# Second layer's S5 preparation spread over more MLP chunks, and S5 copies moved ahead of one squared ReLU

### Which function is being tuned?

```python
def s5_mixer(u, a_re, a_im, log_dt, b_re, b_im, c_re, c_im, d, h0):
    lam = lax.complex(a_re, a_im)
    lam_dt = lam * jnp.exp(log_dt)[:, None]
    a_bar = jnp.exp(lam_dt)
    b_bar = ((a_bar - 1.0) / lam)[..., None] * lax.complex(b_re, b_im)
    bu = jnp.einsum('blgc,gpc->blgp', uf, b_bar)
    _, h = lax.associative_scan(_linear_combine, (a_seq, bu), axis=1)
...
for l in range(DEPTH):                        # DEPTH = 2
    h, ... = mixer_layer(h, ...)              # S5, SSD and retention branches
    hn = rmsnorm(h, p['norm2_w'])
    h = h + jnp.square(jax.nn.relu(hn @ w_mlp_up)) @ w_mlp_down     # D_FF = 4096
y = rmsnorm(h, final_norm_w)
```

### What does the change do?

TensorE's transposes of the four slices move from before chunks 13, 16, 19, 23 to before chunks 14, 18, 22, 25. ScalarE copies the transposes of C and of the states at n = 10 ahead of the squared ReLU of chunk 9 instead of behind it. VectorE's `powers`, done whole after chunk 8, is cut in four and done after chunks 7 to 10; `input_factors` moves from 9 to 11, and the sixteen slice parts and four `keep_slice` are dealt out anew over chunks 12 to 25. The first layer's preparation calls all four parts at once, as before.

```diff
-                            elif n in (13, 16, 19, 23):
-                                s5_input_matrices((13, 16, 19, 23).index(n))
+                            elif n in (14, 18, 22, 25):
+                                s5_input_matrices((14, 18, 22, 25).index(n))
...
                     for n in range(UP_CHUNKS):
-                        if n > 0:
+                        if n > 0 and n != 10:
                             squared_relu(n - 1)
                         at_chunk(n)
+                        if n == 10:
+                            squared_relu(n - 1)
                         keep_first(n, O_HID + PAIR * n)
...
+                    def powers(part):
+                        if part in (0, None):
+                            first_power()
+                        if part in (1, None):
+                            for e_, a_, b_ in ((2, 1, 1), (3, 2, 1), (4, 2, 2)):
+                                product_power(e_, a_, b_)
+                        if part in (2, None):
+                            eighth_power()
+                        if part in (3, None):
+                            quotients()
...
-                        elif n == 8:
-                            powers()
-                        elif n == 9:
+                        elif 7 <= n < 11:
+                            powers(n - 7)
+                        elif n == 11:
                             input_factors()
-                        elif n in (10, 11):
-                            slice_part(0, 2 * n - 20)
-                            slice_part(0, 2 * n - 19)
-                        elif n == 13:
+                        elif n in (12, 13):
+                            slice_part(0, 2 * n - 24)
+                            slice_part(0, 2 * n - 23)
+                        elif n == 14:
                             dve.wait_ge(s["st_out"], 32)
                             keep_slice(0)
                             slice_part(1, 0)
-                        elif n == 14:
-                            for r in range(1, LIFT):
-                                slice_part(1, r)
-                        elif n == 16:
+                        elif n in (15, 16, 17):
+                            slice_part(1, n - 14)
+                        elif n == 18:
                             keep_slice(1)
                             slice_part(2, 0)
-                        elif n == 17:
-                            for r in range(1, LIFT):
-                                slice_part(2, r)
                         elif n == 20:
+                            slice_part(2, 1)
+                            slice_part(2, 2)
+                        elif n == 21:
+                            slice_part(2, 3)
+                        elif n == 22:
                             keep_slice(2)
-                            slice_part(3, 0)
-                        elif n == 21:
-                            for r in range(1, LIFT):
+                        elif n == 24:
+                            for r in range(LIFT):
                                 slice_part(3, r)
-                        elif n == 24:
+                        elif n == 25:
                             keep_slice(3)
```

More of the change, by code:

```diff
@@ L1577, in angles, with first_power @@
                             .then_inc(s["trig_arg"], 1)
-                    def powers():
-                        lre, lim = s5v[:, 0, :], s5v[:, 1, :]
+                    small4 = [trig[:, 1, 0, :], trig[:, 1, 1, :], trig[:, 2, 0, :], trig[:, 2, 1, :]]
+                    lre, lim = s5v[:, 0, :], s5v[:, 1, :]
+                    def first_power():
                         chain.step(V.tensor_tensor(trig[:, 3, 0, :], lre, lre, ALU.mult))
@@ L1591, in powers, with product_power, eighth_power @@
                         chain.wait()
[L1592 to L1595, removed]
+                    def product_power(e_, a_, b_):
+                        cmul(pwr[:, e_, 0, :], pwr[:, e_, 1, :], pwr[:, a_, 0, :], pwr[:, a_, 1, :],
+                             pwr[:, b_, 0, :], pwr[:, b_, 1, :], small4)
+                    def eighth_power():
                         a8 = trig[:, 5, :, :]
@@ L1604, in powers, with quotients @@
                         chain.wait()
+                    def quotients():
                         chain.link(V.tensor_scalar(trig[:, 0, 0, :], pwr[:, 1, 0, :], 1.0, None, ALU.subtract))
@@ L1706, in mixer @@
                     if first:
-                        powers()
+                        powers(None)
                     keep_u(6)
```

### What does the profiler show before the change?

One profiled execution on the slowest core, in us unless ns is written; L12 is line 12 of the kernel. 1 busy time (PEld: TensorE's weight loads), 2 busy tenths in 40 slices (PEclk: granted clock), 3 DMA queues, 4 the chain that ended last, 5 costly groups with the idle time before them and its releaser, 6 DMA issues.

```text
span 1514.3 us, 23934 instructions
## 1 busy us (share of the span) xinstructions
PE 1483.1 (98%) x9302; PEld 1320.1 (87%) x9302; DVE 924.7 (61%) x2519; ACT 457.8 (30%) x1176; POOL 423.6 (28%) x456
## 2 busy tenths in 40 slices
PE   9999999999999999899999999999999999999997
PEld 7888888888778899799998888888887888999997
DVE  3968984595675246688536549618847742564434
ACT  2114444642343122210011352444524421222001
POOL 0002820021220026365420047000213200376642
PEclk9999999999999999899999999999999999999999
DMA  9533423496476459344464434234954844555541
GB/s 269 159 112 112 142 84 112 114 288 209 131 217 208 143 170 209 112 140 165 150 214 142 131 118 142 89 106 136 321 166 133 257 158 158 157 168 167 167 168 57
DMA packets 294453, 242.28 MB, mean 160 GB/s; under 512 B 31966, under 2 KB 292942, under 8 KB 293982
## 3 DMA queue, kind: packets, MB, share of 16 engines
q1 hardware_dynamic: 209392, 200.46, 42.0%
q10 hardware_dynamic: 84948, 40.29, 9.9%
HBM read 219.87 MB, written 21.12 MB: 159 GB/s over the span
## 4 chain that ended last, share of the span: by engine, by line
PE 80%; DVE 14%; ACT 2%; ACTq 1%; issue 1%; DMA 1%; POOL 0%; DVEq 0%
PE psum L629 46%; PE psum L957 24%; PE psum L653 2%; ACT arena L998 2%; PE psum L708 1%; PE psum L710 1%; DVE arena L1767 1%; PE psum L597 1%; PE psum L707 1%; DVE arena L1849 1%; PE psum L873 1%; DVE arena L1718 1%; DVE arena L1650 1%; DVE arena L1639 1%; PE psum L691 1%
## 5 line engine op out<-in xcount | busy, mean ns | idle before, releaser
L629 PE MATMUL psum<-arena 128*128 128x264 f32 x3840 | 872.9, 387 | 2.0 <-ACT arena L998 2.0
L629 PEld LDWEIGHTS psum<-arena 128*128 128x128 f32 x3840 | 725.9, 190 | 134.8 <-ACT arena L998 3.3
L957 PE MATMUL psum<-arena 128*128 128x132 f32 x3584 | 409.1, 276 | 0.2 <-ACT arena L998 0.2
L957 PEld LDWEIGHTS psum<-arena 128*128 128x128 f32 x3584 | 408.0, 190 | 0.5 <-issue 0.3
L998 ACT ACTIVATE arena<-psum 128x264 f32<-128x264 f32 (+13 forms) x532 | 202.2, 403 | 542.3 <-PE psum L629 260.6
L2279 POOL TENSOR_TENSOR arena<-arena 128x512 f32<-128x512 f32 x64 | 110.8, 1731 | 276.1 <-DVE arena L1665 276.1
L998 ACT ACTIVATE arena<-arena 128x128 f32<-128x128 f32 (+2 forms) x297 | 107.4, 436 | 112.1 <-DVE arena L2046 45.7
L2234 POOL PARTITION_BROADCAST arena<-arena x32 | 43.1, 1348 | 306.0 <-DMA arena<-sample_rows 204.5
L1849 DVE SCALAR_TENSOR_TENSOR arena<-arena 128x128 f32<-128x128 f32 x256 | 84.6, 402 | 21.5 <-ACT arena L998 19.7
L1665 DVE TENSOR_TENSOR arena<-arena 128x512 f32<-128x512 f32 x64 | 53.4, 835 | 51.8 <-PE psum L957 51.4
L2283 POOL TENSOR_TENSOR arena<-arena 128x512 f32<-128x512 f32 x64 | 83.6, 1306 | 0.0
(11 more groups left out here) (268 smaller groups left out, 1360.3 us busy)
## 6 DMA issues: line engine op xcount, KB each, us to landing
arena<-in_w_in SPq DMA_DIRECT2D x80, 1024.0 KB, 5.2
arena<-in_w_mlp_up SPq DMA_DIRECT2D x32, 1024.0 KB, 5.4
arena<-in_w_mlp_down SPq DMA_DIRECT2D x32, 1024.0 KB, 5.1
arena<-in_w_s_out SPq DMA_DIRECT2D x16, 1024.0 KB, 5.6
arena<-in_state_ret ACTq DMA_DIRECT2D x16, 512.0 KB, 7.3
out_new_ret_s<-arena ACTq DMA_DIRECT2D x16, 512.0 KB, 7.6
arena<-in_state_ssd ACTq DMA_DIRECT2D x16, 512.0 KB, 5.2
arena<-in_w_ret_out SPq DMA_DIRECT2D x8, 1024.0 KB, 5.2
```

What stands on the lines that cost most here:

```text
L629: mm = pe.matmul(banks[b % 4][:, 0:TOK], ring[:, c, k, (b % 2) * P:(b % 2) * P + P], rhs[:, k, :], start=(k == 0), stop=(k == 7))
L957: mm = pe.matmul(product(i), left[:, k, :], right[:, k, :], start=opens and k == 0 and (up or i in OPENS_BANK), stop=closes and k == 3 and ...
```

### What were the times without the change?

| what | value |
|---|---|
| time, median of 3 runs | 1513.47 us |
| time of the profiled execution | 1516.13 us |
| its span | 1514.3 us |
| PE busy | 1483.1 us (98%) |
| DVE busy | 924.7 us (61%) |
| ACT busy | 457.8 us (30%) |
| POOL busy | 423.6 us (28%) |
| PE's longest wait, at L581, 619.6 to 626.7 us | 7.1 us |

### What was expected?

TensorE, 98% busy, was taken to bound the kernel, so only its waits and clock count. The terms -12.7 + 4.5 + 7.3 + 4.4 + 2.6 gave +6.1, so 1519.5 us, range 1513.0 to 1524.5.

### Did it help?

Change in run time: +1.6%.

| | before | after |
|---|---|---|
| time, median of 3 runs | 1513.47 us | 1539.14 us (1533.67 to 1541.23) |
| ratio to before | | 1.0161, 95% interval 1.0118 to 1.0204 |
| time of the profiled execution | 1516.13 us | 1533.67 us |
| its span | 1514.3 us | 1531.8 us |

The change makes the kernel 25.7 us slower. The forecast was 1519.5 us with a range up to 1524.5, so the side was right and the size far too small. The profiled execution of before is 2.7 us above its median, so the two profiles differ by only 17.5 us.

A forecast was written before the change was run, and what follows sets the result against it.

The forecast's parts named there:

- the old wait and its price: First MLP, ahead of the state transposes: 7.1 us wait and 4.4 us low clock vanish; with 1.2 us smaller waits, saves 12.7.
- slice 3: Four parts after chunk 24, wanted before chunk 25: VectorE done at 742 to 744, a TensorE wait of 6.3 to 8.3 us.
- the term for slice 0: Last two parts after chunk 13, wanted directly before chunk 14: a certain TensorE wait of 4 to 5 us.
- the step that slices 1 and 2 keep their slack: Transposes of slices 1 and 2: claimed to keep their slack, with no wait added to the sum.
- the clock: Old low clock lost 4.4 us; after the new waits, slice 3's should cost 4.4 us, slice 0's perhaps 2.6 on average.
- The strongest counter-case: Both new waits at their shortest (4.2 and 6.3 us minus overlap), clock full in both: about 1511 us; faster had chance 0.09.

### Why the prediction had the side right and the size wrong

The main cause of the 25.7 us: in the new deal the last part of each of the four slices ends on VectorE only after the chunk ahead of its transposes has ended on TensorE. TensorE then waits 9.85, 5.42, 3.34 and 8.23 us, 26.84 us in all, where its idle time in the whole of that MLP had been 8.27 us. With the same work on VectorE, and each slice's transposes a whole chunk or more behind its last part, all four waits vanished, one of 3.8 us for a combining step was left, and the kernel took 1508.05 us. GpSimd's token sums made 8.6 of the 26.84 us (moved two chunks later, they took the first wait to 5.54 and the second to 1.11). Slack can hide them too: in the fastest deal tried, with the transposes before chunks 17, 21, 25 and 29, a part beside them took 6.1 us and TensorE did not wait; that kernel took 1502.54 us.

**Right: the old wait and its price.** The prediction said that ScalarE's copies ahead of the squared ReLU, and the cut powers, would end the 7.1 us wait and the low clock behind it. They did. The reorder alone took 0.9955 of the time of the kernel before; the cut alone took 1.0007 of it, with a wait of 6.40 us still there, so the reorder was what counted. The forecast gain for all waits of this MLP and their clock was 12.7 us. The fastest deal, with a chunk or more of slack for each slice, leaves 0.3 us of idle time in it: there the MLP took 208.12 us where before's profile has 220.58, 12.5 us less. By the medians it was 10.5 us, in part because before's profiled execution, from which the forecast was read, is 2.7 us above its median.

**Right: slice 3.** Its four parts after chunk 24, wanted before chunk 25, were priced at 6.3 to 8.3 us; the wait was 8.23. With the parts after chunks 22 and 23 it was 3.16.

**Wrong, the term for slice 0.** The prediction took 4.2 us from the combining step to the end of two parts, from a place in the old trace where only one instruction ran beside GpSimd, added up to a microsecond of lateness, and came to 4 to 5 us. It was 9.85. The first two parts moved to chunk 12, and there GpSimd does four token sums (sums of the hidden activations for the down chunks) of 1.4 us each; an instruction of VectorE that reads two SBUF operands and starts beside one of them ends after it (1.40 us and not 0.28). One part took 6.7 us and not 1.6, so VectorE's last combining step of chunk 13 came 5.4 us after TensorE had ended that chunk, and the two parts behind it took 4.4 us more. With these token sums moved to chunk 15 the wait was 5.54 us, near what had been forecast: the term was mis-sized by what GpSimd adds, 4.3 us.

The Trainium skill has this in "SBUF — State Buffer", section "Who interferes with whom": a VectorE instruction with two SBUF inputs contends with a GpSimd instruction that reads SBUF, and the later to issue is blocked for the whole of the other; one with at most one SBUF input, outside the two-port modes, is not. The traces agree on both: the products of slices stretched from 0.28 to 1.40 us, while the combining step that reads PSUM and SBUF took 0.42 us beside GpSimd's weight sums at 636.88 us. Reading one operand is not enough to be safe: with the powers cut and nothing else changed, a copy of 128x32 took 1.30 us beside a token sum and 0.17 us alone; whether it ran in a two-port mode no trace here shows.

**Wrong, the step that slices 1 and 2 keep their slack.** That sentence closed the sum without a reason, and it put at nothing 8.8 us of waits: 5.42 before chunk 18, 3.34 before chunk 22. The edit itself speaks against it. In the kernel before, one whole chunk lies between the last part of every slice and its transposes (parts done after chunks 11, 14, 17 and 21, transposes before 13, 16, 19 and 23); in the new deal none does, for any slice (after 13, 17, 21 and 24, before 14, 18, 22 and 25). All that slices 1 and 2 had left is that VectorE has no combining step to wait for after chunks 17 and 21. For slice 1, the fourth set of token sums runs beside its third part, after chunk 16, and stretches it to 7.1 us:

```profile
674.97 1.37 DVE L1649 TENSOR_TENSOR arena<-arena 128x128 f32<-128x128 f32 x1
...
680.52 1.52 DVE L1657 TENSOR_TENSOR arena<-arena 128x256 f32<-128x256 f32 x1
```

With the third and fourth sets both moved two chunks later, this wait fell to 1.11 us. For slice 2, the timeline of the changed kernel shows what made VectorE late:

```profile
704.71 0.43 DVE L2092 TENSOR_TENSOR arena<-arena,psum 128x264 f32<-128x264 f32 x1 [1.05 <-PE psum L957]
...
708.63 0.69 DVE L1683 TENSOR_TENSOR arena<-arena 128x512 f32<-128x512 f32 x1
...
709.97 1.37 DVE L1649 TENSOR_TENSOR arena<-arena 128x128 f32<-128x128 f32 x1
...
716.66 1.36 DVE L1649 TENSOR_TENSOR arena<-arena 128x128 f32<-128x128 f32 x1
...
720.07 0.42 DVE L1657 TENSOR_TENSOR arena<-arena 128x256 f32<-128x256 f32 x1
```

Chunk 19 ends with the combining step at 704.71. VectorE then updates h and waits for ScalarE's square until 708.63, when chunk 20 is more than half over; weight sums, two parts, weight sums and the last part, with the start of each group of parts beside GpSimd's weight sums, take until 720.49. Chunk 21 had ended at 717.20. That this is the cause for slice 2 is read from this one trace and was not tried alone; later transposes for all four slices at once did remove its wait.

Together the waits came out 15.0 us above their terms (5.35 for slice 0, 8.76 for slices 1 and 2, 0.93 for slice 3), of the 19.6 us by which the time passed the forecast; the other 4.6 us are within what executions of the changed kernel differ by, 8 us.

**Roughly right: the clock.** The prediction priced the old low stretch at 4.4 us and the new ones at 7.0 us, 2.6 more. At full clock throughout, the matmuls of this MLP take 207.84 us (in that fastest deal). Before took 212.31, so its low clock cost 4.5 us; the changed kernel took 213.92 in one execution and 218.65 in another, 6.1 and 10.8 us, with the same waits to 0.01 us. After the 3.34 us wait the clock fell to 1.2 GHz in one execution and stayed at 2.4 GHz in the other. So part of the 25.7 us is the clock and differs from execution to execution: the fastest execution had a mean granted clock of 0.991, the median one, 5.5 us longer, 0.985. The Trainium skill, "TensorE: Matmul & The Clock Gate", section "Part 1: The HAM clock gate (the "warmup" mystery)", says that how many matmuls run at the low clock varies from run to run of one kernel, since the clock gate is not aligned with the kernel's start; the two executions agree with that.

**The strongest counter-case** named in the prediction, 1511 us with both new waits short and a full clock, failed on each of its conditions: the two waits were 9.85 and 8.23 us, the clock fell in both, and two waits came that it did not list.

### What carries over to other kernels?

When work for another engine is dealt out over the steps of a loop, write down for every piece when its engine can start it (after what it does for that step anyway, and the tail of the step before) and when the consumer asks, and leave a whole step between; a slack that was taken for granted, without such a list, hid 8.8 us here. Look at what GpSimd does in the same steps: 4 x 1.4 us of two-operand work beside a part of 1.6 us made it 6.7, which slack ahead of the consumer can hide. And where a copy that frees a buffer stands behind a slow operation in an in-order queue, moving it ahead can be the cheapest fix: three lines brought the time to 0.9955 of before, and with each slice's last part a chunk or more ahead of its transposes to 0.9925.

### What did the runs show of the hardware that was not expected?

A wait of 3.34 us on TensorE, equal to 0.01 us in two executions, lowered the granted clock in one (0.63 on average over the next 8 us of work) and not in the other (1.00 over the next 6.5 us). A shorter one did the same: after 2.14 us in the first layer of the kernel before the clock was 0.50 from 69 to 72 us, and after 2.15 us at the same place in an execution of the changed kernel it stayed at 1.00. After longer waits it fell in both profiles, but the low stretch after the work's return had no fixed length: about 3.6 to 4 us after the waits of 9.85, 5.42 and 8.23 us in the first profile, 8.7 us after the 7.1 us wait in the kernel before. Small instructions of VectorE are stretched as much as large ones: one of 128x32 elements went from 0.19 to 1.35 us beside a token sum, so two parts of the powers that took 3.4 us by themselves took 8.4.
